# Token loads, the first norm and some attention steps moved in a hand-written timetable

## The chip, the cores and the metric

The kernel runs on the eight cores of one Trainium2 chip. Every core runs the same program on its own part of the batch: one prompt sequence of 2048 tokens and 16 samples of one token each. The cores exchange nothing. The metric is device time in microseconds (us) of the slowest core. A core has TensorE (PE), VectorE (DVE), ScalarE (ACT), GpSimd (POOL) and SyncE (SP), which here only issues DMAs.

## What is computed

One decoder layer with two parallel head groups, then a SwiGLU feed-forward network (FFN). Cut from the reference:

```python
xn = _rmsnorm(x, norm1_g)
z = einsum('btd,de->bte', xn, w_in)            # D = 1024 -> 1792 columns
xr, gr, q, k, v = split(z)
xc = causal_conv(xr); hs = rglru_scan(xc)      # width-4 convolution, gated recurrence over tokens
rec = hs * gelu(gr)
att = sliding_window_attention(q, k, v, sinks) # 8 heads of 64, 2 KV heads, window 128
mix = concat(_rmsnorm(rec, rec_norm_g), _rmsnorm(att, attn_norm_g))
h = x + mix @ w_out
hn = _rmsnorm(h, norm2_g)
y = h + (silu(hn @ w_gate) * (hn @ w_up)) @ w_down    # D_FF = 2816
y = _rmsnorm(y, final_norm_g)
```

## The kernel before

**Tiles and passes.** The prompt is cut into four tiles `u` of 512 tokens (four blocks `s` of 128). The program is a sequence of passes `t` = -1 to 4. Pass `t` runs the FFN of tile `t` and, between its pieces, the front (norm 1, input projection, recurrence, attention, output projection, norm 2) of tile `u = t + 1`, and norm 1 of tile `u + 1`. The 16 samples go through passes 0 (steps `smp`, 29 of them) and 1.

**Slots.** A pass from 0 to 3 has 68 slots, one FFN piece each: slots 0 to 21 are gate and up matmuls of the first half of the FFN, 22 to 33 its down projection, 34 to 55 and 56 to 67 the same of the second half. A piece is eight matmuls of 128x128 by 128x512. `timetable(t)` yields, slot by slot, the side steps due and then the FFN piece. A task is `(start, stages, name, *args)`; its stage `k` falls in slot `start + at[k]`, by default `start + k`. All five engine programs walk the same list in the same order, and each takes from a step what is its own. So the list sets the order of every engine's queue, SP's DMA queue and POOL's among them, and the order is in-order: an instruction that waits holds all behind it. Within a slot the steps stand in order of their tasks' start, the FFN piece last.

**Steps that the change and the prediction touch.**
- `att u m` (eight per tile, `m`): k=0 scores on PE (L536, two PSUM banks); k=1 row minimum on DVE (L1044, four instructions); k=2 exponentials on ACT (L837) and a sum on POOL (L1288); k=3 transposes of P on PE (L542), for `u` = 3 by a DMA transpose from SP (L1439) instead, and a small ACT exponential (L843); k=4 copy of the transposes to PTS (ACT L850 for `u` = 1, 2); k=5 values on PE (L550, bank `pv`); k=6 three DVE instructions (L1063, L1065, L1072), of which the last, event `o1`, frees bank `pv`. For `u` = 3 the stages stand at `ATT_AT` = (0, 1, 2, 3, 4, 7, 8).
- `rg u a`: input projection of the recurrence (PE L461), convolution on DVE (k=2, 3: L1009, L1012), gates (PE L501, L505), tanh and exponentials on ACT, gelu and square roots (ACT L823, L826), POOL product (L1263) and scan (DVE L1023), the product `rec` (POOL L1271), which `rstat` on PE (L518) reads.
- `norm n1 u s`: k=0 sum of squares on ACT (L762), k=1 power on POOL (L1237, L1240), k=2 scaling on DVE (L962, event `xn`), k=3 transposes on PE (L453), k=4 copy on ACT (L770). `n2` is norm 2, with L965 on DVE.
- `xstg u s` on SP (L1427) loads a block of tokens of 512 KB for norm 1. For `u` >= 2 there is one buffer, XSTG, so the load of block `s` waits for event `xn` of block `s - 1`:
```python
        def xstg(k, u, s):
            if u > 1 and (s or u > 2):
                sp.wait_ge(*after("xn", "n1", *((u, s - 1) if s else (u - 1, 3))))
```
- `tail u i`: norm of the attention output, on ACT, POOL (k=1, L1237 and L1240), DVE (k=2, L1080, event `o2`) and PE (k=3, L559). `wout` is the output projection (PE L572, DVE L1089).
- `ffn` on POOL (L1312) loads the weights of FFN units from DRAM in float32 and converts them; on SP it stores half of the converted units of passes 0 and 1 to a scratch tensor (L1356) and later loads them from there (L1352). Nine buffers WF hold a unit each; a load into a buffer whose unit was to be stored waits for that store to land.
- `adds` (DVE L1107) adds the down projection's PSUM banks FB to the residual and frees them.
- `copies` (pass 2, slot 20): three DMAs on SP (L1381 to L1383) that copy the samples' caches.

**Banks.** All side steps on PE share four PSUM banks, MB. `Banks.take` gives a step, at the time the program is built, the bank whose last reader stands earliest in the timetable, and PE then waits for that reader. So a step that is moved changes which reader a later PE step waits for.

Of the kernel before, what the change touches and what calls it, by code (L numbers as in the profile page):

```python
# [93 lines left out]
class Banks:  # L94
# [17 lines left out]
    def of(self, key):  # L112
# [12 lines left out]
UNITS = 68  # L125
NSLOT = {-1: 52, 0: 68, 1: 68, 2: 68, 3: 68, 4: 14}
RT = 1
STEADY = {"kv": 0, "q": 1, "rg": (4, 16), "rstat": 31, "att": (10, 17, 20, 27, 32, 37, 42, 46), "tail": (34, 35, 45, 54),
          "wout": (39, 41, 51, 60), "n2": (53, 55, 57, 62), "n1": (29, 38, 48, 56), "xres": (12, 13, 14, 15)}
STARTS = {-1: {"kv": 10, "q": 10, "rg": (8, 20), "rstat": 34, "att": (13, 15, 18, 19, 24, 26, 30, 32), "tail": (35, 36, 37, 38),  # L130
               "wout": (40, 41, 42, 43), "n2": (42, 44, 45, 46), "n1": (26, 31, 36, 40), "kv+": 45, "q+": 46},
          0: {"rg": (4, 18), "rstat": 33, "att": (10, 15, 20, 26, 34, 37, 40, 46), "tail": (36, 37, 45, 54),
# [3 lines left out]
          2: STEADY}  # L136
SMP_SLOT = (*range(2, 27), 30, 31, 32, 36, 37)
N2S_SLOT = 38
XSTG_SLOT = 10
ATT_AT = (0, 1, 2, 3, 4, 7, 8)  # L140


def timetable(t):

    u, plan = t + 1, []

    def task(start, stages, name, *args):  # L150
        plan.append((start, ATT_AT if name == "att" and args[0] == 3 else range(stages), name, args))

    if t >= 1:
        for s in range(4):
            if t == NT or s >= 2:
                task(2 * s if t == NT else 0, 1, "adds", t - 1, 1, 1, s)
            task(2 * s + 1 if t == NT else 1 + s, 5, "norm", "f", t - 1, s)
    for h in range(2 if 0 <= t < NT else 0):
        for s in (2, 3, 0, 1):
            task(34 * h + (27 if s >= 2 else 28), 1, "adds", t, h, 0, s)  # L160
        for s in range(4 if not h else 2 if t < NT - 1 else 0):
            task(34 * h + (33 if s < 2 else 34), 1, "adds", t, h, 1, s)
    if t == RT:
        for h in range(2):
            for pair in range(6):
                task(34 * h + min(4 * pair + 4, 23), 2, "sffn", h, pair)
    if t == RT + 1:
        task(1, 2, "sfin")
        task(5, 5, "norm", "fs", 0, 0)
    if t == -1:  # L170
        for s in range(4):
            task(s, 5, "norm", "n1", 0, s)
        task(4, 5, "norm", "sn", 0, 0)
        for n in range(14):
            task(WIN_SLOT[n], 1, "winc", n)
        for k in range(8):
            task(WOUT_SLOT[k], 1, "woutc", 14 + k)
        task(10, 1, "bds")
        task(15, 1, "lead", 0)
        task(NSLOT[-1] - 4, 1, "lead", 1)  # L180
    if t == 0:
        for k, slot in enumerate(SMP_SLOT):
            task(slot, 1, "smp", k)
        task(N2S_SLOT, 5, "norm", "n2s", 0, 0)
    if t == 2:
        task(20, 1, "copies")
    if u < NT:
        at = STARTS[t]
        for v, kv, q in ((u, "kv", "q"), (u + 1, "kv+", "q+")):
            if kv in at:  # L190
                task(at[kv], 5, "kv", v)
                for c in range(4):
                    task(at[q] + c, 2, "q", v, c)
        for pair in range(2):
            task(at["rg"][pair], 15, "rg", u, 2 * pair)
        for m in range(8):
            task(at["att"][m], 7, "att", u, m)
        task(at["rstat"], 3, "rstat", u)
        for s in range(4):
            task(at["tail"][s], 5, "tail", u, s)  # L200
            task(at["wout"][s], 2, "wout", u, s)
            task(at["n2"][s], 5, "norm", "n2", u, s)
            if u:
                task(at["xres"][s], 1, "xres", u, s)
            if u + 1 < NT:
                task(at["n1"][s] - 3 if u else XSTG_SLOT, 1, "xstg", u + 1, s)
                task(at["n1"][s], 5, "norm", "n1", u + 1, s)
    plan.sort(key=lambda p: p[0])
    for j in range(NSLOT[t]):
        side = [(name, at.index(j - start), *args) for start, at, name, args in plan if j - start in at]  # L210
        ffn = [("ffn", j, t)] if 0 <= t < NT else []
        yield from side
        yield from ffn


def norm_slots():

    found = [step[2:5] for t in range(-1, NT + 1) for step in timetable(t) if step[0] == "norm" and step[1] == 2 and step[2] not in ("f", "fs")]
    return {key: n % 2 for n, key in enumerate(found)}


def emit(nc, T, places):
# [204 lines left out]
    def walk(e, steps):  # L427
        for t in range(-1, NT + 1):
            for n, (name, k, *args) in enumerate(timetable(t)):
                T.now = (t, n)  # L430
                if name in steps:
                    steps[name](k, *args)
# [1156 lines left out]
```

## Time and profile before

| | |
|---|---|
| three runs, us | 816.28, 817.17, 919.62; median 817.17 |
| profiled execution | 815.69, span of the slowest core 814.2 |
| spans of the eight cores | 805.4 to 814.2 |
| PE busy | 729.2 us, 90% of the span |
| DVE, ACT, POOL busy | 455.4, 357.9, 194.3 us |
| granted TensorE clock, mean of a core | 0.956 to 0.966 |

The one run at 919.62 was disturbed; the other two and the profiled execution lie within 1.5 us. The span is that of core 0, from its first to its last instruction. A granted clock of 1.00 is 2.4 GHz, 0.50 is 1.2 GHz.

The passes in that span: pass -1 ends at 132 us, pass 0 at 330, pass 1 at 516, pass 2 at 687, and the rest is pass 3 and the last norms.

### The profile page before, as it was taken

How to read it: one execution, taken by the hardware profiler on the slowest of the kernel's cores; microseconds unless marked ns; L12 is line 12 of the kernel's file. 1: busy time of each engine (PE TensorE's matmuls, PEld its weight loads, DVE VectorE, ACT ScalarE, POOL GpSimd, SP SyncE). 2: the span in 40 equal slices, each digit the busy share in tenths (PEclk: the TensorE clock that was granted, in tenths of full speed). 3: DMA queues.
4: the chain of work that ended last, by engine and by line, in shares of the span. 5: the costliest groups of instructions: out<-in, count | busy, mean ns of one | idle time of the engine just before them, and what ended most of it. 6: DMA issues, size and time to landing. Idle time of an engine off the chain costs nothing.

```text
span 814.2 us, 14790 instructions; the slowest of 8 cores (805.4 to 814.2 us)
## 1 busy us (share of the span) xinstructions
PE 729.2 (90%) x4567; PEld 363.9 (45%) x4650; DVE 455.4 (56%) x915; ACT 357.9 (44%) x654; POOL 194.3 (24%) x376
## 2 busy tenths in 40 slices
PE   1876499988989899999899999999879999999994
PEld 1432345544534445545455555544334444444441
DVE  3687852749348454385556555465746654633333
ACT  5386654493547253356465253357633332210102
POOL 3061621233144342124143122022021011100001
PEclk9995689999799999999999999999999999999998
DMA  8996132785778797489777586467765557745532
GB/s 241 314 229 159 53 113 32 131 173 80 190 131 176 145 204 145 119 203 260 168 165 177 118 220 149 124 192 231 139 162 157 132 126 184 257 137 163 154 117 103
DMA packets 74012, 131.76 MB, mean 162 GB/s; under 512 B 20320, under 2 KB 23552, under 8 KB 73776
## 3 DMA queue, kind: packets, MB, share of 16 engines
q1 hardware_dynamic: 59104, 104.99, 43.8%
q0 software_dynamic: 14832, 25.83, 21.8%
q8 instruction: 39, 0.64, 0.3%
q14 instruction: 37, 0.30, 0.1%
HBM read 127.48 MB, written 28.12 MB: 191 GB/s over the span
## 4 chain that ended last, share of the span: by engine, by line
PE 71%; issue 7%; DMA 6%; ACT 6%; DVE 5%; POOL 3%; SPq 1%; DVEq 0%; POOLq 0%; ACTq 0%
PE FB L603 30%; PE FB L632 15%; PE MB L461 7%; PE MB L572 5%; DMA wf_scr<-WF 3%; PE FB L461 2%; DMA RES<-w_in 2%; DMA PTS<-P 2%; PE FB L621 1%; ACT P L837 1%; DVE XC L1012 1%; PE MB L583 1%; PE MB L453 1%; PE FB L572 1%; ACT L826 1%
## 5 line engine op out<-in xcount | busy, mean ns | idle before, releaser
L603 PE MATMUL FB<-XT,WF 128*128 128x512 bf16 x1371 | 317.5, 380 | 2.4 <-issue 0.5
L603 PEld LDWEIGHTS FB<-XT,WF 128*128 128x128 bf16 x1408 | 134.6, 98 | 159.7 <-issue 7.1
L632 PE MATMUL FB<-WF,FFT 128*128 128x512 bf16 x642 | 152.6, 386 | 2.4 <-issue 1.1
L869 ACT ACTIVATE TH<-FB 128x512 f32<-128x512 f32 x88 | 52.6, 597 | 172.1 <-PE FB L603 169.8
L1098 DVE SCALAR_TENSOR_TENSOR TH<-TH,FB 128x512 f32<-128x512 f32 x88 | 60.3, 685 | 114.1 <-PE FB L603 111.0
L1312 POOL DMA_DIRECT2D WF<-w_ffn x102 | 58.2, 575 | 197.5 <-PE MB L583 52.9
L632 PEld LDWEIGHTS FB<-WF,FFT 128*128 128x128 bf16 x660 | 62.9, 99 | 75.3 <-issue 10.2
L1107 DVE TENSOR_TENSOR RES<-FB,RES 128x512 f32<-128x512 f32 x64 | 42.2, 690 | 63.1 <-PE FB L632 58.4
L461 PE MATMUL MB<-XT,WIN 128*128 128x512 bf16 x315 | 76.6, 385 | 0.7
L1237 POOL TENSOR_SCALAR SM<-SM 128x1 f32<-128x1 f32 (+1 forms) x68 | 17.4, 256 | 230.2 <-ACT JUNK L762 214.9
L1100 DVE SCALAR_TENSOR_TENSOR FFT<-FB,TH 128x512 bf16<-128x512 f32 x88 | 60.9, 692 | 9.4
L762 ACT ACTIVATE JUNK<-RES 128x1024 bf16<-128x1024 f32 x36 | 38.0, 1055 | 50.6 <-DVE RES L1107 31.5
L837 ACT ACTIVATE P<-MB,SM 128x256 bf16<-128x256 f32 x112 | 44.1, 473 | 30.1 <-DVE SM L1044 25.0
L461 PEld LDWEIGHTS MB<-XT,WIN 128*128 128x128 bf16 x328 | 31.6, 99 | 35.7 <-issue 1.9
L1240 POOL TENSOR_TENSOR SM<-SM,PW 128x1 f32<-128x1 f32 (+1 forms) x68 | 42.5, 624 | 10.4 <-POOL SM L1237 0.4
L1044 DVE CUSTOM_DVE_ANT_0 MB<-MB,MASK,NSINK 128x256 f32<-128x256 f32 x96 | 40.8, 486 | 3.1 <-PE MB L536 3.1
L1012 DVE SCALAR_TENSOR_TENSOR XC<-XR,COLS,XC 128x512 f32<-128x512 f32 x48 | 36.1, 752 | 5.3
L1089 DVE SCALAR_TENSOR_TENSOR RES<-MB,SM,RES 128x512 f32<-128x512 f32 x28 | 20.9, 750 | 29.6 <-PE MB L572 29.6
L770 ACT COPY XT<-MB 128x1024 bf16<-128x1024 bf16 x24 | 24.1, 1009 | 29.3 <-PE MB L453 29.3
L1288 POOL TENSOR_TENSOR SM<-SM,COLS 128x4 f32<-128x4 f32 x32 | 10.6, 332 | 97.2 <-DVE SM L1044 74.2
L1023 DVE TENSOR_TENSOR_SCAN TI<-XR,HCAR,TI 128x512 f32<-128x512 f32 x16 | 25.8, 1622 | 8.4 <-POOL TI L1263 8.4
L453 PE MATMUL MB<-IDB,XN 128*128 128x128 bf16 (+1 forms) x200 | 16.6, 231 | 15.2 <-DVE XN L962 15.2
(250 smaller groups left out, 869.8 us busy)
## 6 DMA issues: line engine op xcount, KB each, us to landing
WF<-wf_scr SPq DMA_DIRECT2D x162, 256.0 KB, 3.1
WF<-w_ffn POOLq DMA_DIRECT2D x94, 256.0 KB, 6.1
wf_scr<-WF SPq DMA_DIRECT2D x64, 256.0 KB, 6.8
RES<-xp SPq DMA_DIRECT2D x16, 512.0 KB, 8.3
y_p<-RES SPq DMA_DIRECT2D x16, 512.0 KB, 4.9
RES<-w_in SPq DMA_DIRECT2D x14, 512.0 KB, 7.3
XSTG<-xp SPq DMA_DIRECT2D x9, 512.0 KB, 8.0
RES<-w_out SPq DMA_DIRECT2D x8, 512.0 KB, 5.8
```

The lines of the kernel that those rows point to most:

```text
L461: ins = e.matmul(ps[:, :], WIN[:, ch, c, :], XT1[:, c, :], start=(c == 0), stop=(c == 7))
L572: ins = e.matmul(ps[:, :], x, WOUT[:, c, dh * 512:(dh + 1) * 512], start=(c == 0), stop=(c == 7))
L603: ins = e.matmul(FB[ib][:, :], w, XT2[:, c, :], start=(c == 0), stop=(c == 7))
L632: ins = e.matmul(FB[s][:, :], FFT[:, fl * 512 + s * 128:fl * 512 + (s + 1) * 128], w, start=(fl == 0), stop=(fl == HF - 1))
L837: e.activation(P[m % 2][:, hc * 256:(hc + 1) * 256], MB.of(("sc", u, m, hc // 2))[:, (hc % 2) * 256:(hc % 2 + 1) * 256], AF.Exp, bias=SM[: ...
L869: e.activation(TH[:, f % 2, :], FB[2 * fl % 4][:, :], AF.Tanh, scale=0.5).then_inc(*done("th", t, f))
L1012: e.scalar_tensor_tensor(xc[:, :], xr[:, j:j + 512], cw(j), xc[:, :], ALU.mult, ALU.add).then_inc(*done("conv", u, c, j))
L1098: e.scalar_tensor_tensor(TH[:, f % 2, :], TH[:, f % 2, :], 1.0, FB[(2 * fl + 1) % 4][:, :], ALU.add, ALU.mult).then_inc(*done("thu", t, f))
L1100: e.scalar_tensor_tensor(FFT[:, fl * 512:(fl + 1) * 512], FB[2 * fl % 4][:, :], 0.5, TH[:, f % 2, :], ALU.mult, ALU.mult).then_inc(*done(" ...
L1107: e.tensor_tensor(x, FB[s][:, :], x, ALU.add).then_inc(*done("add", t, h, dh, s))
L1240: e.tensor_tensor(dst, src, col if n == 1 else col.broadcast_to([src.shape[0], n]), ALU.pow).then_inc(*done(names[1], *key))
L1312: e.dma_start(out=WF[:, n % NW, 0:width(n)], in_=wf_d[n % UNITS, :, 0:width(n)]).then_inc(*landed(*unit_landed(n)))
```

## The change

Only the timetable changes: no instruction is added or removed. Three groups of steps move.

**Pass 2 (tile 3).** `att` 1, 2 and 3 start at slots 15, 21 and 26 instead of 17, 20 and 27.

**Pass 0 (tile 1), attention.** A table `STAGE_AT` gives single tasks stages of their own. `att 1 0` has k=5 and 6 one slot later (16 and 17), `att 1 1` has k=3 to 6 one slot later (19 to 22), `att 1 3` has k=3 to 6 two slots later (31 to 34).

**Passes 0 and 1, norm 1 and its loads.** Pass 0: `n1 2 s` starts at 35, 43, 51, 59 instead of 35, 41, 46, 52, and `xstg 2 s` stands at 31, 38, 46, 54 instead of 32, 38, 43, 49. Pass 1: `n1 3 s` starts at 28, 37, 47, 56 instead of 28, 38, 50, 56, and `xstg 3 s` stands at 24, 31, 40, 50 instead of 25, 35, 47, 53. A token load thus stands in the slot behind the one in which its buffer comes free.

```diff
-STEADY = {"kv": 0, "q": 1, "rg": (4, 16), "rstat": 31, "att": (10, 17, 20, 27, 32, 37, 42, 46), "tail": (34, 35, 45, 54),
+STEADY = {"kv": 0, "q": 1, "rg": (4, 16), "rstat": 31, "att": (10, 15, 21, 26, 32, 37, 42, 46), "tail": (34, 35, 45, 54),
...
-              "wout": (42, 44, 51, 59), "n2": (53, 55, 57, 61), "n1": (35, 41, 46, 52), "xres": (23, 24, 25, 38)},
+              "wout": (42, 44, 51, 59), "n2": (53, 55, 57, 61), "xstg": (31, 38, 46, 54), "n1": (35, 43, 51, 59), "xres": (23, 24, 25, 38)},
...
-              "wout": (44, 46, 54, 61), "n2": (53, 55, 57, 63), "n1": (28, 38, 50, 56), "xres": (12, 13, 14, 15)},
+              "wout": (44, 46, 54, 61), "n2": (53, 55, 57, 63), "xstg": (24, 31, 40, 50), "n1": (28, 37, 47, 56), "xres": (12, 13, 14, 15)},
...
+STAGE_AT = {(0, "att", 1, 0): (0, 1, 2, 3, 4, 6, 7), (0, "att", 1, 1): (0, 1, 2, 4, 5, 6, 7), (0, "att", 1, 3): (0, 1, 2, 5, 6, 7, 8)}
...
     def task(start, stages, name, *args):
-        plan.append((start, ATT_AT if name == "att" and args[0] == 3 else range(stages), name, args))
+        at = ATT_AT if name == "att" and args[0] == 3 else range(stages)
+        plan.append((start, STAGE_AT.get((t, name) + args, at), name, args))
...
-                task(at["n1"][s] - 3 if u else XSTG_SLOT, 1, "xstg", u + 1, s)
+                task(at["xstg"][s] if u else XSTG_SLOT, 1, "xstg", u + 1, s)
...
-        side = [(name, at.index(j - start), *args) for start, at, name, args in plan if j - start in at]
+        side = [(name, k, *args) for start, at, name, args in plan for k, slot in enumerate(at) if j - start == slot]
```

## Rows read from the trace of the kernel before

**Rows 1.** Page, busy time: engine, us, share of span, instructions.

```profile
PE 729.2 (90%) x4567; PEld 363.9 (45%) x4650; DVE 455.4 (56%) x915; ACT 357.9 (44%) x654; POOL 194.3 (24%) x376
```

**Rows 2.** Windows, core 0: length, busy us per engine, clock, DMA share, GB/s.

```profile
131.00:245.00 114.00, 104.14 (x630) 54.00 (x640) 62.24 (x143) 58.01 (x102) 33.66 (x59) 0.94 0.70 133
```

**Rows 3.** Cores: span and mean granted clock.

```profile
core 0: 814.2 us, clock 0.958
...
core 4: 814.0 us, clock 0.958
```

**Rows 4.** Timeline, PE, pass 0: start, us, line; in brackets idle before it.

```profile
179.22 0.41 PE L550 MATMUL MB<-VTOK,PTS 128*128 128x65 bf16 x8 [1.81 <-ACT PTS L850]
...
194.87 0.64 PE L711 MATMUL MB<-IDF,XSTG 16*128 16x16 f32 x8 [0.72 <-DVE RES L1198]
...
200.46 0.38 PE L501 MATMUL MB<-XCB,BDA 128*128 128x512 bf16 x1 [1.07 <-DVE O L1072]
200.94 5.44 PE L720 MATMUL MB<-RES 128*128 128x8 f32 x32
```

**Rows 5.** Timeline, DVE, slot 21 of pass 0.

```profile
199.89 0.42 DVE L1072 TENSOR_TENSOR O<-MB,SM 128x256 f32<-128x256 f32 x1
200.23 0.54 DVE L1009 TENSOR_SCALAR XC<-XR,COLS 128x512 f32<-128x512 f32 x1
...
204.48 0.49 DVE L1044 CUSTOM_DVE_ANT_0 MB<-MB,MASK,NSINK 128x256 f32<-128x256 f32 x1
```

**Rows 6.** Timeline, PE, later in pass 0 (slots 29, 48 and 58).

```profile
230.33 1.01 PE L542 MATMUL MB<-IDB,P 128*128 128x128 bf16 x8 [3.45 <-ACT P L837]
...
285.16 0.58 PE L559 MATMUL MB<-IDB,O 128*128 128x128 bf16 x4 [2.99 <-DVE O L1080]
...
309.71 0.61 PE L453 MATMUL MB<-IDB,XN 128*128 128x128 bf16 x8
```

**Rows 7.** Windows of 5 us behind two of these waits.

```profile
230.00:235.00 5.00, 4.45 (x19) 2.10 (x20) 1.65 (x2) 2.24 (x5) 0.27 (x1) 0.67 0.72 180
...
285.00:290.00 5.00, 4.79 (x30) 2.67 (x32) 3.38 (x11) 3.25 (x8) 2.76 (x5) 0.71 0.99 141
```

**Rows 8.** Timeline, SP's issues in pass 0, third token load and the stores behind.

```profile
287.17 0.33 SPq L1427 DMA_DIRECT2D XSTG<-xp  x1
287.59 8.05 SPq L1356 DMA_DIRECT2D wf_scr<-WF  x4
```

**Rows 9.** Chain that ended last, 240 to 290 us: start, us, what.

```profile
269.66 12.32 DMA wf_scr<-WF
```

**Rows 10.** Page, DMA issues: count, KB each, median us to landing.

```profile
wf_scr<-WF SPq DMA_DIRECT2D x64, 256.0 KB, 6.8
```

**Rows 11.** Timeline, POOL, pass 0.

```profile
282.52 0.54 POOL L1312 DMA_DIRECT2D WF<-w_ffn  x1 [10.75 <-DMA wf_scr<-WF]
...
297.55 0.54 POOL L1312 DMA_DIRECT2D WF<-w_ffn  x1 [5.23 <-DMA wf_scr<-WF]
...
306.04 0.56 POOL L1240 TENSOR_TENSOR SM<-SM,PW 128x1 f32<-128x1 f32 x1
```

**Rows 12.** Timeline, ACT, pass 1, before slot 39.

```profile
438.43 1.06 ACT L762 ACTIVATE JUNK<-XSTG 128x1024 bf16<-128x1024 f32 x1
```

**Rows 13.** Timeline, PE, pass 1, slot 39, core 0.

```profile
440.62 0.38 PE L559 MATMUL MB<-IDB,O 128*128 128x128 bf16 x4 [0.68 <-ACT PTS L850]
```

**Rows 14.** The same step on core 4, timeline, PE.

```profile
441.82 0.52 PE L559 MATMUL MB<-IDB,O 128*128 128x128 bf16 x4 [3.93 <-ACT PTS L850]
```

**Rows 15.** Timeline, PE, pass 2, core 0.

```profile
576.63 0.39 PE L536 MATMUL MB<-KT,QB 64*128 64x256 bf16 x4 [1.79 <-ACT P L837]
...
598.58 0.60 PE L550 MATMUL MB<-VTOK,PTS 128*128 128x65 bf16 x8 [4.47 <-DMA PTS<-P]
```

**Rows 16.** Timeline, PE, pass 2, core 3.

```profile
592.30 6.52 PE L632 MATMUL FB<-WF,FFT 128*128 128x512 bf16 x16 [3.09 <-DVE RES L1107]
```

**Rows 17.** Timeline, SP's issues, pass 2, core 0.

```profile
577.92 0.65 SPq L1381 DMA_DIRECT2D s_cc<-sc  x1
...
584.86 7.34 SPq L1439 DMA_TRANSPOSE PTS<-P  x1
```

More of the change, by code:

```diff
@@ L205, in timetable @@
             if u + 1 < NT:
-                task(at["n1"][s] - 3 if u else XSTG_SLOT, 1, "xstg", u + 1, s)
+                task(at["xstg"][s] if u else XSTG_SLOT, 1, "xstg", u + 1, s)
                 task(at["n1"][s], 5, "norm", "n1", u + 1, s)
     plan.sort(key=lambda p: p[0])
+    assert all(start + at[-1] < NSLOT[t] for start, at, name, args in plan), t
     for j in range(NSLOT[t]):
-        side = [(name, at.index(j - start), *args) for start, at, name, args in plan if j - start in at]
+        side = [(name, k, *args) for start, at, name, args in plan for k, slot in enumerate(at) if j - start == slot]
         ffn = [("ffn", j, t)] if 0 <= t < NT else []
```

## The prediction, made before the changed kernel was run

> **What bounds the kernel now.** I read the page first: PE is busy for 90% of the span, DVE for 56% [rows 1]. So PE sets the time, and a change of order can win only PE's idle time. Then the windows by pass: in slots 0 to 33 of pass 0 PE is idle for 10 of 114 us and the granted clock falls to 0.94 [rows 2]. Then PE's timeline, for each idle stretch and what ended it. In pass 0 it waits for a PSUM copy in slot 15, for DVE in slots 20 and 22 [rows 4], 3.45 us for the exponentials of attention step 3 in slot 29 and 2.99 us for the attention output's norm in slot 48 [rows 6]. In pass 2 it waits 1.79 us in slot 20 and 4.47 us in slot 27 for a DMA transpose [rows 15]. Behind long waits the clock falls too: it was 0.67 and 0.71 in the 5 us behind the two of rows 6 [rows 7]. With a part x of 5 us at half speed, 1 - x/2 = 0.69, so some 3 us ran at 1.2 GHz and cost 1.5 us more. The cores differ by up to 9 us in the span, and cores 0 and 4 are level at the top [rows 3], so what is worth something must help both.
>
> **Slots 15 to 20 of pass 0: nothing.** The values of `att 1 0` go one slot later, and the scores of `att 1 1` come first. The bank rule then gives these scores the bank that the same ACT copy (L850) frees for which the values waited 1.81 us [rows 4]. PE stops at the same place for the same event: 0. The transposes of `att 1 1`, a slot later, no longer wait for their exponentials, but PE only arrives earlier at L711 in slot 20, which already waits for DVE [rows 4], and DVE is busy without a break there: 0.
>
> **Slot 22 of pass 0: a loss of 4.4 us.** This edit makes a wait. k=6 of `att 1 1` (L1063 to L1072, event `o1`) goes from slot 21 to 22, so on DVE it now stands behind the convolution of slot 21 (L1009, L1012) and the four minima of `att 1 2` (L1044). These run from 200.23 to 204.97 [rows 5]. By the bank rule the next PE user of the freed bank is the samples' value product, L720, 32 small float32 matmuls, which took another bank before and began at 200.94 [rows 4]. The convolution starts 0.9 us earlier without `o1` ahead of it, ends with the minima at 204.1, `o1` takes 1.0, and L720 begins near 205.3: 205.3 - 200.9 = 4.4. Behind L720 on PE stands all else. The lower bound is 3.9, if the minima are quicker by what PE saves ahead; the upper one is 4.4 plus 1.5 for the clock, 5.9. I take 4.4, as the clock is low behind L720 already [rows 2].
>
> The Trainium skill, page "TensorE: Matmul & The Clock Gate", section Terms, prices a slow clock at the throttled time times (1 - K/N), a half here. That is the working from rows 7, and by that rule the wait of 4.4 us would carry a charge like that of the others: the sum would be worse by 1.5 us. This trace shows the charge behind both waits of rows 6.
>
> **Slot 29 of pass 0: a gain of 4.9 us.** The transposes of `att 1 3` go two slots later, behind two FFN pieces and a sample matmul, some 5.9 us of PE work from the start of slot 28; the exponentials end 5.3 us after it. The wait of 3.45 [rows 6] and its clock, 1.5 [rows 7], go: -4.9. The ACT chain starts from PE's own slot 27, so the 4.4 us of slot 22 shift both alike. The cover is only 0.6 us; each us that ACT is later than that costs one back. Bounds: -4.9 and -2.9.
>
> **Slot 48 of pass 0: a gain of 4.2 us.** What is late here is a queue. SP's load of token block 2 waits for `xn` of block 1; the store of unit 44 stands behind it, was issued at 269.66 and took 12.32 us [rows 9]; POOL waited 10.75 us for it before it loaded a unit [rows 11], and the attention norm's power stands behind that load; DVE's L1080 and PE's L559 followed [rows 6]. Now that token load stands in slot 46, behind the store, so the store goes out when its unit has landed, some 10 us earlier; at 12.3 us to landing it is still there before POOL wants the buffer. Gain 2.99 + 1.5 = 4.5. The next store behind the moved load (unit 46) now holds POOL in slot 47 and with it the sum L1288 that ACT needs in slot 49: 0.3 us by my working, 1.5 at most. Net -4.2, bounds -4.5 and -3.0. Cores with a shorter wait here gain less.
>
> **Slot 58 of pass 0: a loss of 2.6 us.** The same mechanism makes a new wait. The load of token block 3 now stands in slot 54 and waits for `xn` of block 2 in slot 53, where it stood in slot 49 before. The store of unit 54 is behind it, the weight load of slot 55 on POOL behind the store, and behind that the power of norm 2, block 1, which was through at 306.6 [rows 11] for transposes at 309.71 [rows 6]. From the start of slot 53: 1.5 us until the store is issued, its landing, 0.6 for POOL's load, 0.9 for the power, 1.3 for DVE; PE reaches slot 58 after 9.8 us. The first store behind the third token load left at 287.59 and released POOL at 297.55, about 9.4 us after [rows 8, 11]; the one of rows 9 took 12.3; the median is 6.8 [rows 10]. I take 8, since POOL stands still meanwhile: 1.5 + 8 + 2.8 - 9.8 = 2.5, say 2.6 with the handovers. Bounds: 1.3 (6.8 us) and 6.8 plus 1.5 of clock (12.3 us).
>
> **Pass 1: a gain of 0.7 us.** In slot 39 PE waits for the copy L850 [rows 13], which stands on ACT behind the squares of `n1 3 1` [rows 12], and these read the token block. On core 4 that wait is 3.93 us [rows 14]. The load goes from slot 35 to 31, the squares a slot earlier: -0.7 on core 0, -3.9 on core 4. The price: SP waits in slot 31 for `xn` of block 0, with stores and weight loads behind. These loads are needed eight slots later, about 15 us; a landing of 12 is covered: 0. Without the cover it is the slow rival below.
>
> **Pass 2: a gain of 3.9 us.** `att 3 1` two slots earlier and `att 3 2` one later take away the wait in slot 20, and the value product of `att 3 2` goes to slot 28. Its transposes took 13.5 us (584.86 to 598.3), because the cache copies, issued from 577.92 [rows 17], filled the queue. SP reached those copies behind the transposes of `att 3 1`, which waited for its exponentials; these are past by slot 18 now, the copies leave some 3.5 us earlier, and the transposes land near 595, when PE gets to slot 28 at about 596.6. Gone are 1.79 + 4.47 and 1.5 of clock, 7.8. New are: the input matmul of slot 17 for the exponentials of `att 3 1`, 1.1; the convolution later on DVE by the minima moved ahead of it, 0.8 in slot 20; banks in slots 22 and 23, read by ACT and DVE a moment before, 2.0. Sum 3.9. Net -3.9. On core 3 the transposes were in time, and PE waited 3.09 us for the FFN's adds behind the scan, `o1` and minima instead [rows 16]; there two of these three leave the place before the adds, and the net is -1.3. Bounds: -1.3 and -5.5.
>
> **Sum.** 0 + 4.4 - 4.9 - 4.2 + 2.6 - 0.7 - 3.9 = -6.7 us. From the profiled execution's 815.7 that gives 809.0; the median of the runs shown, 817.2, is 1.5 above it, so 810.5.
>
> **Rivals.**
> - *The waits only move.* Banks are short, and PE takes each wait at the next bank. For it: slots 15 to 20 show just that. Against it: those of slots 29, 48 and 27 are waits for data, not for a bank. If two of the three big gains came back as bank waits, -6.7 + 4.9 + 3.9 = +2: with the medium case, 815 to 819. The Trainium skill, page "Perfetto Trace Analysis", section Optimization Strategy, reads a bubble that repeats as too little PSUM for the next tile. By that rule the time is this rival's; the releasers in rows 6 and 15 do not bear it out.
> - *Slower: stores behind token loads.* Every token load now makes SP wait for `xn` one slot after it is due, in slots 46 and 54 of pass 0 and 31, 40 and 50 of pass 1. If a store or load behind one of them lands over 12 us later, POOL or PE stops as in slot 48, for 2.99 + 1.5 = 4.5 us. Three such places instead of the one above: -6.7 - 2.6 + 3 x 4.5 = +4.2, so 821. It decides from two places on.
> - *More than forecast.* The store of slot 54 lands in 6.8 us or less and L720's wait is only 3.9: -6.7 - 2.6 - 0.5 - 1.6 (pass 2 at its bound) = -11.4, so 806 and a little below.
>
> **How the numbers follow.** Forecast, 806 to 815: 0.50. Waits only move, 815 to 819: 0.20. Slower by the stores, over 819: 0.15. More, under 806: 0.15. The range 804 to 820 leaves out a tenth at each side. A difference of 2% is 16 us, about what a measurement of this kernel can tell from no change. Faster by over 2%, below 800.8, needs every gain on all cores and no loss: 0.04. Slower by over 2%, above 833.5, needs the store mechanism at four or five places: 0.03. Within 2%: 0.93.
>
> **What the new profile would show.** Right: L720 idle 5 us before it, released by DVE L1072; no wait before L542 in slot 31; none before L559 in slot 48; POOL's load in slot 55 released by a store, and L453 in slot 58 waiting for DVE L965 by 2 to 3 us; pass 2, slots 14 to 34, four us shorter on core 0. Wrong: L720 starting at once (then the bank rule was misread), the wait of slot 48 unchanged (then not the token load held the store), or waits of PE for weights (DMA WF) in pass 1.

## The result and the profile after

The changed kernel takes 810.53 us (median of 12 runs) against 817.38 us for the kernel before in the same batch. The ratio is 0.9921, with a 95% interval from 0.9903 to 0.9938: 5 to 8 us less, so within 2%, and a real difference. The forecast was 810.5. Executions in which the cores of a die ran at a lower granted clock, 900.52 and 907.72 us of the changed kernel among them, are left out of the ratio and of the means over executions below.

The first things to read after are the cores and the page's busy time. These are the spans of the changed kernel by core (all eight lie between 804.1 and 808.5 us):

```profile
core 0: 807.5 us, clock 0.960
...
core 4: 807.6 us, clock 0.961
...
core 6: 808.5 us, clock 0.959
```

Cores 0 and 4, which set the time before at 814.2 and 814.0 us [rows 3], are each some 6.5 us shorter, and core 6 is now the last. Core 7 is 5.6 us shorter, cores 1, 2 and 5 only 1.4 to 1.8, and cores 3 and 6 are 0.8 and 2.2 us longer than in the trace before.

Which core is the slowest changes from one execution to the next. In 37 executions of the kernel before, timed beside the experiments, the span of a core was 810.6 us in the mean, that of the slowest 816.0, and the slowest and the fastest lay 10.9 apart; in ten of the changed kernel it was 806.9, 808.8 and 3.9. So the cores gained 3.7 us in the mean, and the slowest gained 7.2, because the cores now lie closer together.

The busy time of core 6 on the page:

```profile
PE 735.2 (91%) x4650; PEld 363.4 (45%) x4650; DVE 454.6 (56%) x915; ACT 357.9 (44%) x654; POOL 196.4 (24%) x376
```

Nothing here says what changed: the work is the same as in [rows 1], where 83 records of PE's instructions are missing, and the difference lies in PE's idle time and its clock, place by place. So the first table is not from the page but worked out from the traces of all runs of this study. For each core it takes the start of PE's first instruction in a slot and subtracts it from the start in a later slot. Each field is the mean over the eight cores, with the least and the most in brackets, in us. p0 is pass 0.

```
kernel                        p0 14-28         p0 28-34         p0 47-50         p0 54-60         p1 34-42         p2 14-34
before                     48.0 (46.7-49.7) 19.8 (18.2-21.0)  7.9 ( 6.3-10.8) 15.4 (15.4-15.4) 20.5 (19.3-24.2) 51.4 (50.0-53.0)
changed                    54.5 (54.4-54.8) 14.6 (14.6-14.6)  5.9 ( 5.8- 5.9) 17.9 (17.1-19.8) 18.4 (18.4-18.4) 48.9 (48.9-48.9)
e1 pass 2 only             48.8 (46.7-49.7) 19.6 (18.2-21.0)  8.6 ( 6.3-11.0) 15.4 (15.4-15.4) 19.6 (19.3-20.8) 49.0 (49.0-49.0)
e2 attention p0 only       54.2 (53.6-54.4) 14.6 (14.6-14.6)  8.5 ( 6.3-11.0) 15.4 (15.4-15.4) 19.7 (19.3-20.4) 51.4 (50.0-53.2)
e3 norms, loads only       48.9 (46.7-49.7) 19.4 (18.2-20.9)  5.8 ( 5.8- 5.9) 18.7 (17.3-19.5) 18.4 (18.4-18.4) 53.5 (50.9-55.0)
e4 changed, o1 back        47.0 (44.9-47.4) 14.6 (14.6-14.6)  5.8 ( 5.8- 5.9) 18.7 (17.6-20.1) 18.4 (18.4-18.4) 48.9 (48.9-48.9)
e5 changed, load 3 later   54.4 (54.4-54.5) 14.6 (14.6-14.6)  5.9 ( 5.8- 5.9) 15.4 (15.4-15.4) 18.4 (18.4-18.4) 48.9 (48.9-48.9)
e7 changed, att 1 3 only   48.9 (46.8-49.7) 14.6 (14.6-14.6)  5.8 ( 5.8- 5.9) 18.2 (17.4-19.7) 18.4 (18.4-18.4) 48.9 (48.9-48.9)
e8 both repairs            47.1 (45.7-47.4) 14.6 (14.6-14.6)  5.9 ( 5.8- 5.9) 15.4 (15.4-15.4) 18.4 (18.4-18.4) 48.9 (48.9-48.9)
e9 loads alone             47.0 (45.0-47.5) 14.6 (14.6-14.6)  5.9 ( 5.8- 5.9) 15.4 (15.4-15.4) 19.3 (19.3-19.3) 48.9 (48.9-49.5)
e10 e8, att 1 3 only       49.3 (48.1-49.7) 14.6 (14.6-14.6)  5.8 ( 5.8- 5.9) 15.4 (15.4-15.4) 18.4 (18.4-18.4) 48.9 (48.9-48.9)
e11 e9, load 2 back        46.8 (45.7-47.5) 14.6 (14.6-14.6)  8.6 ( 6.1-10.2) 15.4 (15.4-15.4) 19.3 (19.3-19.3) 48.9 (48.8-48.9)
```

The first two lines hold the result. The change gives 5.2 us in slots 28 to 34, 2.0 in 47 to 50, 2.1 in pass 1 and 2.6 in pass 2, and takes 6.5 in slots 14 to 28 and 2.5 in 54 to 60, in the mean over the cores: together 3 us less. Look at the brackets too: a wait that differs between the cores before (6.3 to 10.8 us) is the same 5.9 on all of them after. Outside these six stretches the two kernels differ by at most 0.7 us on any core, except for the start-up pass. The change does not touch that pass, but it was 2.7 us shorter on core 7 and 2.3 longer on core 4, so the span of one core in one trace is no exact measure.

Each stretch shows in the timeline. First PE of the changed kernel in pass 0, core 0, slots 20 to 22 (start, busy time, line, and in brackets the idle time before it and what ended it). Behind the added table and the new lines in the planner every line number is three higher than before, so L720 is now L723:

```profile
195.59 0.64 PE L714 MATMUL MB<-IDF,XSTG 16*128 16x16 f32 x8 [2.25 <-DVE RES L1201]
...
201.86 0.38 PE L504 MATMUL MB<-XCB,BDA 128*128 128x512 bf16 x1
205.86 5.52 PE L723 MATMUL MB<-RES 128*128 128x8 f32 x32 [3.62 <-DVE O L1075]
```

And DVE of the same core, the end of its queue before L723 may go:

```profile
204.74 0.14 DVE L1047 DVE_READ_ACCUMULATOR2_ANT SM<- 128x1 f32 x1
204.74 0.15 DVE L1066 TENSOR_TENSOR SM<-MB,SM 128x4 f32<-128x4 f32 x1
205.00 0.18 DVE L1068 RECIPROCAL SM<-SM 128x4 f32<-128x4 f32 x1
205.29 0.42 DVE L1075 TENSOR_TENSOR O<-MB,SM 128x256 f32<-128x256 f32 x1
```

The copy `o1` stands behind the last of the minima now and ends at 205.71; L723 begins at 205.86. In [rows 4] it began at 200.94 without a wait. From the start of slot 14 (175.05 before, 175.25 after) that is 25.9 against 30.6 us.

Later in pass 0 the waits of slots 29 and 48 [rows 6] are gone: the transposes, now in slot 31, and the step in slot 48 begin with no idle time before them.

```profile
234.42 1.90 PE L635 MATMUL FB<-WF,FFT 128*128 128x512 bf16 x8
236.16 0.61 PE L545 MATMUL MB<-IDB,P 128*128 128x128 bf16 x8
...
281.86 0.39 PE L562 MATMUL MB<-IDB,O 128*128 128x128 bf16 x4
```

Slot 58 has the new one. PE, then SP, POOL and DVE, core 0:

```profile
302.89 1.89 PE L635 MATMUL FB<-WF,FFT 128*128 128x512 bf16 x8
307.57 0.61 PE L456 MATMUL MB<-IDB,XN 128*128 128x128 bf16 x8 [2.79 <-DVE XN L968]
```

```profile
295.64 0.33 SPq L1430 DMA_DIRECT2D XSTG<-xp  x1
296.06 2.33 SPq L1359 DMA_DIRECT2D wf_scr<-WF  x4
```

```profile
304.38 0.60 POOL L1315 DMA_DIRECT2D WF<-w_ffn  x1 [4.42 <-DMA wf_scr<-WF]
305.06 0.18 POOL L1240 TENSOR_SCALAR SM<-SM 128x1 f32<-128x1 f32 x1
305.39 0.56 POOL L1243 TENSOR_TENSOR SM<-SM,PW 128x1 f32<-128x1 f32 x1
```

```profile
306.13 1.28 DVE L968 SCALAR_TENSOR_TENSOR XN<-RES,SM,GB 128x1024 bf16<-128x1024 f32 x1 [3.89 <-POOL SM L1243]
```

Read them from SP on: the store leaves right behind the token load of block 3, POOL waits for it, then loads its unit and works out the power, DVE scales the norm, and PE may transpose. From the first store's issue to POOL's release are 8.3 us.

In pass 2 the wait for the transposes [rows 15] is gone. PE's waits between slots 14 and 34 on core 0 are now five of 0.5 to 0.7 us and one of 0.2:

```profile
565.77 1.89 PE L464 MATMUL MB<-XT,WIN 128*128 128x512 bf16 x8 [0.59 <-ACT P L840]
573.45 0.38 PE L504 MATMUL MB<-XCB,BDA 128*128 128x512 bf16 x1 [0.62 <-ACT XCB L803]
574.04 1.89 PE L606 MATMUL FB<-XT,WF 128*128 128x512 bf16 x8 [0.21 <-DVE FFT L1103]
579.44 0.38 PE L504 MATMUL MB<-XCB,BDA 128*128 128x512 bf16 x1 [0.66 <-ACT TI L813]
582.37 0.38 PE L508 MATMUL MB<-XCB,BDX 128*128 128x512 bf16 x1 [0.71 <-DVE O L1075]
596.84 3.61 PE L635 MATMUL FB<-WF,FFT 128*128 128x512 bf16 x16 [0.46 <-DVE RES L1110]
```

SP's issues there: the cache copies leave at 571.55, and the transposes of `att 3 2` are issued 11.5 us later.

```profile
571.55 0.65 SPq L1384 DMA_DIRECT2D s_cc<-sc  x1
572.26 0.57 SPq L1385 DMA_DIRECT2D s_k<-ck  x1
572.87 0.59 SPq L1386 DMA_DIRECT2D s_v<-cv  x1
...
583.07 2.34 SPq L1442 DMA_TRANSPOSE PTS<-P  x1
```

### The profile page after: what moved, and what is told of

Same layout as the page of the kernel before. It is cut to its first block, busy times and chain, and to the rows that moved or that the text cites. A ratio compares the mean times of both kernels' runs of the same rounds, so it can differ in the third digit from the quotient of the medians.

```text
span 808.5 us, 14865 instructions; the slowest of 8 cores (804.1 to 808.5 us)
## 1 busy us (share of the span) xinstructions
PE 735.2 (91%) x4650; PEld 363.4 (45%) x4650; DVE 454.6 (56%) x915; ACT 357.9 (44%) x654; POOL 196.4 (24%) x376
## 4 chain that ended last, share of the span: by engine, by line
PE 76%; DVE 7%; issue 6%; ACT 5%; DMA 3%; POOL 2%; SPq 1%; DVEq 0%; POOLq 0%; ACTq 0%
PE FB L606 32%; PE FB L635 15%; PE MB L464 7%; PE MB L575 6%; PE FB L464 2%; DMA RES<-w_in 2%; PE FB L624 1%; DVE XC L1015 1%; PE MB L586 1%; PE MB L456 1%; DVE MB L1047 1%; DMA wf_scr<-WF 1%; PE FB L575 1%; PE MB L723 1%; ACT P L840 1%
## 5 line engine op out<-in xcount | busy, mean ns | idle before, releaser
L606 PE MATMUL FB<-XT,WF 128*128 128x512 bf16 x1408 | 321.5, 380 | 0.7 <-DVE RES L1110 0.4
L635 PE MATMUL FB<-WF,FFT 128*128 128x512 bf16 x660 | 154.5, 384 | 0.5 <-DVE RES L1110 0.5
L464 PE MATMUL MB<-XT,WIN 128*128 128x512 bf16 x328 | 78.7, 385 | 0.6 <-ACT P L840 0.6
L575 PE MATMUL MB<-WOUT,REC 128*128 128x512 bf16 x112 | 30.4, 396 | 0.0
```

The lines of the kernel that those rows point to most:

```text
L464: ins = e.matmul(ps[:, :], WIN[:, ch, c, :], XT1[:, c, :], start=(c == 0), stop=(c == 7))
L575: ins = e.matmul(ps[:, :], x, WOUT[:, c, dh * 512:(dh + 1) * 512], start=(c == 0), stop=(c == 7))
L606: ins = e.matmul(FB[ib][:, :], w, XT2[:, c, :], start=(c == 0), stop=(c == 7))
L635: ins = e.matmul(FB[s][:, :], FFT[:, fl * 512 + s * 128:fl * 512 + (s + 1) * 128], w, start=(fl == 0), stop=(fl == HF - 1))
```

## The experiments

All were timed in five rounds beside the kernel before. In the diffs, lines of STEADY and STARTS are cut to the entry that differs.

### Each part of the change by itself

**e1_pass2_only.** The kernel before, with one edit:

```
-STEADY = {... "att": (10, 17, 20, 27, ...
+STEADY = {... "att": (10, 15, 21, 26, ...
```

> The kernel before with the pass 2 edit alone (attention starts 15, 21, 26 for 17, 20, 27). My theory, that each part of the change acts at its own place and the parts add up: slots 14 to 34 of pass 2 are shorter by 4.1 us on cores 0, 3 and 6, by 1.1 on cores 1, 4 and 7 and by 2 to 3 on cores 2 and 5, as in the changed kernel, and nothing else moves. Core 0 goes from 814.2 to about 810; core 4 (814.0) only to 813, and it sets the time: 1.3 us less than before, about 816. Rival, the waits only move (what slots 20 and 27 lose comes back at later banks): 0, and slots 34 to 67 longer by what slots 14 to 34 gained.

Measured: 812.68 us, ratio 0.9927 [0.9901, 0.9953], 6.0 us less by the ratio. Slots 14 to 34 of pass 2 take 49.0 us on all eight cores. The place is as expected, and the size is not: I took core 4's wait from one trace of the kernel before and held it for core 4's own. In three traces with the old pass 2 (before, e2, e3; e3 differs from before in the passes ahead of it) this stretch took 50.0 to 55.0 us, and which core had which length changed: core 4 had 50.0, 50.0 and 55.0. The mean is 52.1, so the edit is worth 3.1 us in the mean and up to 6 on the core that has it worst, and the slowest core sets the time.

**e2_att0_only.** The kernel before with the new table of attention steps:

```
+STAGE_AT = {(0, "att", 1, 0): (0, 1, 2, 3, 4, 6, 7), (0, "att", 1, 1): (0, 1, 2, 4, 5, 6, 7), (0, "att", 1, 3): (0, 1, 2, 5, 6, 7, 8)}
```

> The kernel before with STAGE_AT alone (the later attention steps of block 1 in pass 0). Parts that add up: slots 14 to 23 of pass 0 longer by 4.8 us on core 0 (6.6 in the mean over the cores), slots 28 to 34 shorter by 5.1 on core 0 (5.2 in the mean); core 0 about level at 814, core 4 level, cores 1 and 3 some 3 us longer but still under core 0: 817, no change. Rival, that part of the loss in slots 14 to 23 belongs to the token loads or norms of the change: slots 14 to 23 longer by less than 4, and the time 2 us or more under before.

Measured: 816.37 us, ratio 0.9975 [0.9960, 0.9991]. Slots 14 to 28 are longer by 6 us, slots 28 to 34 shorter by 5: loss and gain belong to this part alone, and nearly cancel. The time is some 2 us less, where I had expected no change. The rival, that the loads or norms have a share in the loss, is out.

**e3_norm_only.** The kernel before with the new `xstg` and `n1` slots of passes 0 and 1:

```
-0: "n1": (35, 41, 46, 52)      (its loads three slots ahead)
+0: "xstg": (31, 38, 46, 54), "n1": (35, 43, 51, 59)
-1: "n1": (28, 38, 50, 56)
+1: "xstg": (24, 31, 40, 50), "n1": (28, 37, 47, 56)
```

> The kernel before with the norm 1 and token load slots alone (passes 0 and 1), the attention as before. Parts that add up: slots 47 to 50 of pass 0 shorter by 5.0 us on core 0 and 3.8 on core 4, slots 54 to 60 longer by 2 to 3, pass 1 slots 34 to 42 shorter by 0.8 on core 0 and 5.8 on core 4. Core 0 ends 2.4 us earlier, core 4 7 us, so core 0 sets the time: about 815. Rival, the wait of slot 48 comes from the traffic of the token load and not from the store's place in SP's queue: the wait only goes to another slot, slots 47 to 60 are level, time 817.

Measured: 816.31 us, ratio 0.9979 [0.9962, 0.9996], 1.7 us less. Slots 47 to 50 take 5.8 us on every core, slots 54 to 60 take 18.7, pass 1 takes 18.4: each as expected. The rival (slots 47 to 60 level) is half true by size, since the new wait of slot 58 takes back what slot 48 gave, but it is a separate wait, as e5 shows.

The three parts give 6.0, 2.0 and 1.7 us by their ratios, 9.7 together, where the whole gives 6.5. The intervals are some 2.1, 1.3 and 1.4 us wide to each side of the parts and 1.4 of the whole, so this is at the edge of what they allow. The stretches in the traces add up, core by core; the time of the slowest core need not.

### The loss in slot 22

**e4_o1_back.** The changed kernel with k=6 of `att 1 1` in slot 21, behind its k=5:

```
-(0, "att", 1, 1): (0, 1, 2, 4, 5, 6, 7)
+(0, "att", 1, 1): (0, 1, 2, 4, 5, 6, 6)
```

> The changed kernel, with one step put back: k=6 of att 1 1 (the copy o1 on DVE) in slot 21, behind its k=5, and so ahead of the convolution and the minima on DVE. My theory, that the samples' value product in slot 22 waits for the bank that o1 frees: its wait of 5 to 7 us is gone and its 32 small matmuls take 5.4 us again and not 7; slots 14 to 23 come back to within 1.5 us of before, the rest stays as in the changed kernel: 5 to 6.5 us under it, about 805. Rival, that the product waits for the minima themselves (its data), whatever o1 does: the wait stays, 810.5.

Measured: 805.00 us, ratio 0.9823 [0.9793, 0.9853]. Slots 14 to 28 fall from 54.5 to 47.0 us, below even the kernel before. PE of core 0 there:

```profile
196.99 0.72 PE L714 MATMUL MB<-IDF,XSTG 16*128 16x16 f32 x8 [2.25 <-DVE RES L1201]
...
203.16 0.38 PE L504 MATMUL MB<-XCB,BDA 128*128 128x512 bf16 x1
203.38 3.70 PE L723 MATMUL MB<-RES 128*128 128x8 f32 x32
```

L723 begins with no wait, as `o1` ends at 202.74. The minima end only at 207.5, so the rival, that the product waits for them, is out. Its 32 matmuls take 3.70 us, where they took 5.52 in the changed kernel and 5.44 in [rows 4]. So there are two costs in the one step: the wait, and what the clock charges behind it. The same 32 weight loads on core 5, as least, median and most ns, in the kernel before and in e4 (where the median is the same to the nanosecond), and on core 1 of the changed kernel:

```profile
L720 PEld LDWEIGHTS MB<-RES x32: 186/192/333, 198.7 to 202.7; 128*128 128x128 f32 x32
```

```profile
L723 PEld LDWEIGHTS MB<-RES x32: 186/192/192, 201.3 to 204.7; 128*128 128x128 f32 x32
```

```profile
L723 PEld LDWEIGHTS MB<-RES x32: 287/333/333, 205.2 to 211.7; 128*128 128x128 f32 x32
```

The windows of those stretches on core 1 (length, busy time of PE, PEld, DVE, ACT and POOL, granted clock, DMA share, GB/s), before and after:

```profile
200.90:206.40 5.50, 5.10 (x33) 4.85 (x33) 5.08 (x14) 1.16 (x3) 0.19 (x1) 0.76 0.25 43
```

```profile
205.20:212.20 7.00, 7.00 (x33) 6.98 (x33) 1.14 (x2) 1.36 (x4) 0.23 (x1) 0.50 0.31 40
```

After a wait of 5.28 us (core 1) the whole product runs at 0.50, the lower of the two levels (1.2 GHz). Before, seven of the eight cores have a median of 192 ns (their slowest loads took 333 to 338 ns). Core 0, from which the prediction was worked out, is the exception with 314 ns.

**e7_att3_only.** The changed kernel with one entry left:

```
-STAGE_AT = {(0, "att", 1, 0): ..., (0, "att", 1, 1): ..., (0, "att", 1, 3): (0, 1, 2, 5, 6, 7, 8)}
+STAGE_AT = {(0, "att", 1, 3): (0, 1, 2, 5, 6, 7, 8)}
```

> The changed kernel with only the entry of att 1 3 left in STAGE_AT: att 1 0 and att 1 1 of pass 0 keep their steps of before. Theory of the prediction, that the later values and scores of these two steps are worth nothing in slots 15 to 20 and only o1's slot costs: the same as the kernel with o1 put back, 805.0, slots 14 to 23 some 33.4 us in the mean. Rival, that the two moves do give something there (0.9 us, the difference of 33.4 to the 34.3 of the kernels with the old steps): slots 14 to 23 take 34.3 us and the time is 806. Second rival, that the gain of slots 28 to 34 needs all three entries: slots 28 to 34 at 18 to 21 us again and the time near 811.

Measured: 804.17 us, ratio 0.9851 [0.9832, 0.9870]. Slots 28 to 34 are at 14.6 us, so the entry of `att 1 3` does that work by itself. Slots 14 to 23 take 34.6 us, and up to slot 28 the stretch takes 48.9 against 47.0 of e4: the two other moves are worth 1.9 us. The measured times can't tell the two kernels apart; the traces can.

### The wait of slot 58, and both repairs

**e5_load3_later.** The changed kernel with the third moved load of pass 0 two slots later:

```
-0: "xstg": (31, 38, 46, 54)
+0: "xstg": (31, 38, 46, 56)
```

> The changed kernel with one number different: the load of token block 3 in pass 0 stands in slot 56 instead of 54, so that the store of unit 54 is ahead of it on SP. My theory, that the wait in slot 58 is that store's place behind a token load that waits for xn of block 2: the store leaves when its unit has landed, POOL loads unit 55 and works out norm 2's power for block 1 in time, the wait before L456 in slot 58 is gone, slots 54 to 60 take 15.4 us on every core instead of 17.1 to 19.8, and the time is 2 to 3 us under the changed kernel, about 808. Rival, that it is the token load's traffic or the landing time of stores as such, wherever they stand: the same wait in slot 58 or now in slot 60, 810.5.

Measured: 807.26 us, ratio 0.9883 [0.9861, 0.9904]. Slots 54 to 60 take 15.4 us on every core, as before the change. SP of core 0:

```profile
286.25 0.32 SPq L1359 DMA_DIRECT2D wf_scr<-WF  x1
296.65 0.33 SPq L1430 DMA_DIRECT2D XSTG<-xp  x1
297.07 2.68 SPq L1359 DMA_DIRECT2D wf_scr<-WF  x3
```

One store went out 10 us ahead of the token load instead of right behind it, and this alone removes the wait. The other stores still stand behind the load, with the same traffic; PE no longer waits for them.

**e8_o1_and_load.** Both edits, that of e4 and that of e5.

> Both repairs at once: the changed kernel with o1 of att 1 1 in slot 21 and the load of token block 3 in slot 56. If the two waits are separate and each is gone for good, their gains add up: 5.5 + 2.5 = 8 under the changed kernel, slots 14 to 23 at 33.4 us and slots 54 to 60 at 15.4, about 802. If either wait only moves to a later slot: 805 or more.

Measured: 800.02 us, ratio 0.9803 [0.9782, 0.9823], with e9 the fastest kernel here: 16 us under before and 10 under the changed kernel. That is 2 us better than expected, and the interval lies on both sides of 2%. All six stretches are within 0.3 us of the lowest of any run together, and no wait moved.

**e10_att3_load.** e8 with only the entry of `att 1 3`, as in e7.

> Both repairs, and the later steps of att 1 0 and att 1 1 left out (only att 1 3 stays in STAGE_AT). If these two moves are worth what the traces of the kernels with and without them show in slots 14 to 28 (48.9 us against 47.0 in the mean over the cores): 802. By the prediction, which put them at nothing: 800, as with both repairs.

Measured: 802.28 us, ratio 0.9813 [0.9789, 0.9837]. The interval overlaps that of e8, so the time alone proves nothing; slots 14 to 28 take 49.3 us against 47.1, a second pair that shows 2 us. Where they are: core 2's windows from slot 14 to 22 and from 22 to 28, first e10, then e8.

```profile
175.50:200.90 25.40, 20.66 (x125) 9.86 (x125) 20.74 (x43) 13.61 (x24) 12.26 (x19) 1.00 0.66 114
200.90:225.20 24.30, 24.23 (x126) 14.00 (x127) 10.96 (x34) 11.83 (x21) 4.06 (x9) 0.79 0.76 179
```

```profile
173.20:201.10 27.90, 23.48 (x123) 10.75 (x124) 22.01 (x44) 13.73 (x24) 11.82 (x19) 0.88 0.58 114
201.10:220.40 19.30, 19.30 (x127) 11.09 (x126) 10.26 (x33) 11.68 (x21) 4.08 (x9) 1.00 0.78 207
```

PE stands idle about as long in both (4.8 and 4.4 us, the length less the busy time of both windows). Length times what the clock lacks to 1 is 24.3 x 0.21 = 5.1 us in e10 and 27.9 x 0.12 = 3.3 us in e8, so on this core 1.8 of the 2.5 us between the two kernels are clock. The moves bring about half of the idle time together in slot 20 (2.25 us before L714), and the dip falls in the dense FFN matmuls before L723 and is over when L723 begins. Why the dip is shorter then was not tried.

### The store behind the token load

**e9_loads_alone.** e8 with norms put back, loads still moved:

```
-0: "n1": (35, 43, 51, 59)
+0: "n1": (35, 41, 51, 59)
-1: "xstg": (24, 31, 40, 50), "n1": (28, 37, 47, 56)
+1: "xstg": (24, 31, 41, 53), "n1": (28, 38, 50, 56)
```

> The kernel with both repairs, and norm 1 put back to its slots of before where the loads allow it: block 1 of pass 0 at 41 for 43, blocks 1 and 2 of pass 1 at 38 and 50 for 37 and 47, with the loads of pass 1 in 24, 31, 41, 53. My theory, that the token loads' places on SP do the work and not the norms' later slots: slots 47 to 50 of pass 0 still 5.9 us and slots 34 to 42 of pass 1 still 18.4 us on every core, the time as with both repairs, 800. Rival, that the norm's later slot took the wait of slot 48 away: 6.3 to 11 us in slots 47 to 50, 802 to 804.

Measured: 800.71 us, ratio 0.9807 [0.9781, 0.9833], as e8. Slots 47 to 50 stay at 5.9 us with the norm of block 1 back in slot 41. In pass 1 I was half right: the spread (19.3 to 24.2 us before) is gone, so the early loads remove the long waits there, but all cores take 19.3 and not 18.4. The last 0.8 us belongs to the norms' new slots, or to the loads of blocks 2 and 3, which had to move back with them; the two were not tried apart.

**e11_load2_back.** e9 with the load of block 2 where it was:

```
-0: "xstg": (31, 38, 46, 56)
+0: "xstg": (31, 38, 43, 56)
```

> As the kernel with norms of before and loads alone moved, with one number different: the load of token block 2 of pass 0 in slot 43, where it stood before, and not in 46. My theory, that this load holds the store of unit 44 and this store the weight load, the power and the norm of slot 48: slots 47 to 50 take 6.3 to 11 us again, differently on each core, and the time is 2 to 4 us over its partner, about 803. Rival, that the wait hangs on block 3's load or on the norms: 5.9 us and 800.

Measured: 804.16 us, ratio 0.9847 [0.9823, 0.9871], 3.5 us over e9. One number brings the wait back with its old spread, 6.1 to 10.2 us. Core 4 shows the whole chain again, in SP, POOL and PE:

```profile
262.63 0.33 SPq L1430 DMA_DIRECT2D XSTG<-xp  x1
263.05 1.18 SPq L1359 DMA_DIRECT2D wf_scr<-WF  x2
```

```profile
274.96 0.54 POOL L1315 DMA_DIRECT2D WF<-w_ffn  x1 [10.22 <-DMA wf_scr<-WF]
275.57 0.19 POOL L1240 TENSOR_SCALAR SM<-SM 128x1 f32<-128x1 f32 x1
275.91 0.56 POOL L1243 TENSOR_TENSOR SM<-SM,PW 128x1 f32<-128x1 f32 x1
```

```profile
277.60 0.38 PE L562 MATMUL MB<-IDB,O 128*128 128x128 bf16 x4 [2.39 <-DVE O L1083]
```

It is the picture of [rows 8, 9, 11], at another core's time: POOL waits 10.22 us where it waited 10.75.

## Why the prediction was right, and where it was not

The forecast of the time was right, in part by luck. Its sum is borne out for the core and the execution on which it was worked out. On core 0, by the same differences of slot starts: slots 14 to 28 +4.7 (forecast 0 + 4.4), 28 to 34 -5.1 (-4.9), 47 to 50 -5.0 (-4.2), 54 to 60 +3.0 (+2.6), pass 1 -0.8 (-0.7), pass 2 -4.1 (-3.9). The sum is -7.3 against -6.7. Half a microsecond for the transposes moved past slot 60 comes on top, and core 0's span ends 6.7 us earlier.

The step from there to the time is not borne out. Core 0 was the slowest in the profiled execution, but in only two of the 37 above; its span there fell from 811.3 us in the mean to 807.6, by 3.7. Over all cores the six stretches give +6.5, -5.2, -2.0, +2.5, -2.1 and -2.6, 3 us together where 6.7 was forecast. The slowest core gained 7.2 all the same, since the removed waits differed from core to core and the spread went with them. The prediction had no term for that: it took the waits of one core in one trace, where they were long, and this came to about the same number.

**Slots 15 to 20, nothing.** Missed, by two opposite amounts. PE did arrive at slot 20 no earlier (the wait before L714 grew from 0.72 to 2.25 us, the saved time given back, as argued), and half a microsecond more was lost, as DVE's own chain for L714 ran that much later. But e7 and e10 show that the two moves are worth 1.9 to 2.2 us once `o1` is out of the way. The step counted waits and left out where the clock falls, which in e10 and e8 on core 2 is most of the difference.

**Slot 22, a loss of 4.4.** The mechanism was right in each link, and e4 shows it: put `o1` back and the wait is gone. L723 is 4.7 us late on core 0 from slot 14, or 4.2 without the half microsecond of slot 20. The idle time before it is 3.62 us there and not the 5 that the prediction named; on core 1 it is 5.28. The size was off on the other cores. The prediction took 4.4 and no charge, "as the clock is low behind L720 already". The row that it names for this, [rows 2], is a mean over 114 us and shows no place; this window of core 0 does (same columns):

```profile
205.00:210.00 5.00, 4.67 (x16) 2.82 (x18) 1.26 (x3) 2.52 (x8) 0.76 (x2) 0.50 0.43 85
```

The reason held on core 0 alone, where the product takes 5.52 us after 5.44. On the other seven most of L720's weight loads had run at the full clock, and the wait put them at the lower level. Slots 14 to 28 grew by 6.5 us in the mean, and by 6.1 or more on each of the seven, over the upper bound of 5.9. The Trainium skill, page "TensorE: Matmul & The Clock Gate", section Terms, prices the slow clock at a half of the throttled time; by that rule the charge of 1.5 us belonged in the sum, and the windows of core 1 agree with it rather than with my reason for leaving it out: length times what the clock lacks to 1 is 5.5 x 0.24 = 1.3 us before and 7.0 x 0.50 = 3.5 after, 2.2 more.

**Slot 29, -4.9.** Right: 14.6 us on all cores, a mean gain of 5.2; e7 shows that the entry of `att 1 3` does it alone. The thin cover of 0.6 us held on every core.

**Slot 48, -4.2.** Right in its mechanism, which e11 and e9 pin to one number: the load's slot on SP, not the norm's. The new small wait behind the sum L1288, put at 0.3, did not show, and core 0 gained 5.0. Cores with a shorter wait gained less, as said (0.5 us on three of them).

**Slot 58, +2.6.** Right, link by link as listed for the new profile. Store to POOL's release took 8.3 us where 8 was taken, and the wait is 2.79. e5 shows that the order on SP is the cause and that the wait need not be there at all.

**Pass 1, -0.7 on core 0 and -3.9 on core 4.** 0.8 on core 0 and 5.8 on core 4, half as much again there. e9 splits it: the long waits go by the loads, and the last 0.8 us by the norms or the loads that moved with them.

**Pass 2, -3.9 on core 0.** The sum held, its parts less well. The copies left 3.8 us earlier from the start of slot 14 (forecast 3.5), and the wait for the transposes is gone: they landed at 592.8 and PE came to slot 28 at 594.2, a cover of 1.4 us. The three new waits are there but shorter than put, 0.59 for 1.1, 0.62 for 0.8 and 0.66 + 0.71 for 2.0, and a fourth of 0.46 us, for the adds in slot 29, was not in the sum. The bound for core 3, -1.3, was wrong: it gained 4.0.

**The rivals.** "The waits only move" is out: e4, e5 and e8 take waits away one by one, and none turns up elsewhere. The Trainium skill, page "Perfetto Trace Analysis", section Optimization Strategy, says that the same gap repeating can mean too little SBUF or PSUM for the next tile. The waits here were not of that kind: e8 is 10 us faster than the changed kernel with the same buffers. "Slower, by stores behind token loads" had a real mechanism, but it struck at one place, as forecast; behind the loads of slot 46 and of pass 1 no wait of PE shows in these stretches. The wait of slot 22 and that of slot 58 together are what kept the change from -16 us.

## What to carry to other kernels

Before a step is moved one slot later, list what stands ahead of it there on its engine, and who takes the buffer that it frees: here one copy put behind some 5 us of other work on DVE cost 7 us, and putting it back a slot gave about as much as the whole change. In an in-order DMA queue put a load that must wait for a buffer behind the stores that others wait for, not ahead. And work out a wait on several cores and executions: its size varies, the slowest core sets the time, and a wait that is removed takes the spread with it.

## What the runs showed of the hardware

The lengths of the same waits differ between the cores, and between traces whose code in that stretch is the same, by up to 5 us (50.0 to 55.0 in pass 2, 6.3 to 11.0 in slots 47 to 50), while a stretch from which the wait is gone has the same length on all eight cores to 0.1 us (slots 28 to 34, 47 to 50). This was not expected: I read the kernel before as if core 0 were always the slow one.

Small float32 matmuls show the clock more plainly than any window. The weight load of one took 192 ns where the window's granted clock was 1.00 (e8, core 2) and 333 ns where it was 0.50 (changed kernel, core 1), 1.7 times as long, and the 32 of them 3.70 us against up to 6.96.

The stores did not get faster: their median landing time was 6.5 to 7.2 us before, by core, and 6.6 to 7.5 after. What changed is whether the next load of their buffer waits for them.
